# Decoder layer on eight cores: feed-forward two blocks behind the attention, keys staged by ScalarE, small products in column groups

## The edit

- Output projection and feed-forward of block n - 2 (before: n - 1) run with block n. `attnT` and `om` get two buffers. At the end the output projection of block 15 is put among the ticks of block 14's feed-forward, and block 15's feed-forward comes last.
- In the front, the output projection now comes ahead of V, and the transposes of its result ahead of gr/gv. The gate products (`gt`) stand among V instead of the output projection.
- The keys of masked blocks are staged by DMAs issued on ScalarE's queue (before: GpSimd's); the block rows come from a bf16 copy. Attention starts at tick 5 instead of 3 in these blocks.
- The last three slices of `w_ada` (9 to 11) are worked off in block 1 instead of block 0; the casts of the feed-forward weights are spread over blocks 0 to 2.
- `kn`/`qn` (squared norms), `gg` (gate-down) and `am` (adaLN) write four groups of 32 PSUM rows by turns; the operands behind them are padded to 128 rows.

```diff
+LAG = 2
@@ Plan
-        for n in range(self.nb + 1):
+        for n in range(self.nb + LAG):
             self.front(n)
             self.ticks(n)
@@ front: order of the items
-        here, prev = n < self.nb, n > 0
-        f, T, b = n - 1, n % self.nblk, n // self.nblk
+        here, f = n < self.nb, n - LAG
+        prev = 0 <= f < self.nb - 1
...
         if prev:
             for ch in range(2):
                 s = self.wslot(("out", ch))
                 for tt in range(NT):
                     self.group("op", f, ch * 4 + tt, s)
...
+            s = self.vslot if n == 0 else self.wslot(("in", 2576, 512))
+            for i in range(4):
+                self.group("V", n, i, s)
+                if n:
+                    self.otr(n - 1, i)
+                if prev:
+                    add(("xs", f, 1, i))
...
+                if masks and i:
+                    self.gt(n, T, i - 1)
...
+        if prev:
+            self.tp(f, 1, 0, None)
+            self.tp(f, 1, 1, None)
         if here:
...
             for i in range(4):
                 self.group("gr", n, i, sr)
...
                 self.group("gv", n, i, sv)
...
-            if prev:
-                self.tp(f, 1, 0, None)
-                self.tp(f, 1, 1, None)
@@ ticks
-        u0 = 3 if T >= 2 else 0
+        u0 = 5 if T >= 2 else 0
+        if here and T >= 2:
+            add(("kst", n))
...
+            if late and t > 32 and t % 2 and t < 49:
...
+                self.group("op", f + 1, i, oslot, "L")
@@ GpSimd's queue: staging goes, casts wait for later points
-                for pr in range(4):
-                    for c in range(g % nblk + 1):
-                        if pr:
-                            sc_done(e, g, pr - 1, c)
-                        ks = slice(c * TB, (c + 1) * TB)
-                        e.dma_start(out=kst[0][0:64, ks], in_=Kt[0:64, pr, ks]).then_inc(kst_in[c], 16)
-                        e.dma_start(out=kst[1][64:128, ks], in_=Kt[64:128, pr, ks]).then_inc(kst_in[c], 16)
@@ ScalarE
+            def stage(e, pr, c):
+                ks = slice(c * TB, (c + 1) * TB)
+                e.dma_start(out=kst[0][0:64, ks], in_=Kt[0:64, pr, ks]).then_inc(kst_in[c], 16)
+                e.dma_start(out=kst[1][64:128, ks], in_=Kt[64:128, pr, ks]).then_inc(kst_in[c], 16)
+                elif kind == "kst":
+                    g = it[1]
+                    ready(e, ("qk", g, 3))
...
+                    e.dma_start(out=kst[0][64:128, :], in_=wb_hot.ap()[:, :]).then_inc(hot_in, 16)
+                    e.dma_start(out=kst[1][0:64, :], in_=wb_hot.ap()[:, :]).then_inc(hot_in, 16)
+                    freed(e, ("K", g, 3))
+                    for c in range(g % nblk + 1):
+                        stage(e, 0, c)
@@ ScalarE, after the exponentials of one step
+                    if g % nblk >= 2 and kt % 4 == 3 and pr < 3:
+                        stage(e, pr + 1, kt // 4)
@@ TensorE: column groups
-                            r0 = 64 * (kc % 2)
-                            mm = e.matmul(ps[k][r0:r0 + 4, cols], lhsT=cactT[:, kc * 4:kc * 4 + 4], rhs=w[:, kc, :], start=(kc < 2), stop=(kc >= 6))
+                            r0 = 32 * (kc % 4)
+                            mm = e.matmul(ps[k][r0:r0 + 32, cols], lhsT=cactT[:, kc, :], rhs=w[:, kc, :], start=(kc < 4), stop=(kc >= 4))
@@
-                        mm = e.matmul(ps[k][0:16, :], lhsT=wgg[:, kc, :], rhs=hT[0][:, kc, :], start=(kc == 0), stop=(kc == 7))
+                        r0 = 32 * (kc % 4)
+                        mm = e.matmul(ps[k][r0:r0 + 32, :], lhsT=wgg[:, kc, :], rhs=hT[0][:, kc, :], start=(kc < 4), stop=(kc >= 4))
@@
-                        mm = e.matmul(ps[k][0:8, :], lhsT=cb[:, 256 + pr * 8:264 + pr * 8], rhs=sq[:, pr, :], start=(pr == 0), stop=(pr == 3))
+                        mm = e.matmul(ps[k][32 * pr:32 * pr + 32, :], lhsT=cb[:, 256:288], rhs=sq[:, pr, :], start=True, stop=True)
@@ VectorE: the output projection has a scratch of its own
-                    e.tensor_tensor(out=rp[:], in0=ps[k][:, :], in1=gate_a[:, ch * 512:(ch + 1) * 512], op=ALU.mult).then_inc(free[k], 1)
+                    e.tensor_tensor(out=ro[:], in0=ps[k][:, :], in1=gate_a[:, ch * 512:(ch + 1) * 512], op=ALU.mult).then_inc(free[k], 1)
```

More of the change, by code:

```diff
@@ L99, in __init__ @@
         self.wlast = {}
-        self.rings = {"A": [4, 5, 6, 0, 1, 2, 3, 7], "F": [4, 5], "G": [6, 7]}
-        self.turn = {"A": 0, "F": 0, "G": 0}
+        self.rings = {"A": [4, 5, 6, 0, 1, 2, 3, 7], "F": [4, 5], "G": [6, 7], "L": [0, 1, 2, 3]}
+        self.turn = {"A": 0, "F": 0, "G": 0, "L": 0}
+        self.loads = 0
+        self.nload = {}
         self.step = 0
@@ L143, in __init__, with load @@
             self.items.append(("so", self.nb - 1, tt))
+    def load(self, kind, m, tt):
+        self.loads += tt == 0
+        self.nload[kind, m] = 16 * self.loads
+        self.items.append((kind, m, tt))
     def bank(self, key, k, filled=True):
@@ L204, in front @@
         add = self.items.append
-        here, prev = n < self.nb, n > 0
-        f, T, b = n - 1, n % self.nblk, n // self.nblk
+        here, f = n < self.nb, n - LAG
+        prev = 0 <= f < self.nb - 1
+        T, b = n % self.nblk, n // self.nblk
+        masks = here and T >= 2
         self.turn["A"] = 0
@@ L233, in front @@
             add(("sqq", n))
-            s = self.vslot if n == 0 else self.wslot(("in", 2576, 512))
-            for i in range(4):
-                self.group("V", n, i, s)
-                if prev:
[L238 to L244, removed]
+            if n == 1:
+                self.am(9)
+                self.ada(8)
+        else:
+            if n == self.nb:
+                for i in range(4):
+                    self.otr(n - 1, i)
+            for i in range(4):
+                add(("fin", f - 1, i))
+        if f > 0:
+            for tt in range(NT):
+                add(("so", f - 1, tt))
         if prev and f % self.nblk == 0:
@@ L262, in front @@
                         add(("st", f, 1, tt))
-                    elif gts:
-                        self.gt(n, T, gts.pop(0))
-                    if ch == 0 and tt == 0 and here:
+                    if here and ch == 0 and tt == 1:
                         self.gz(n)
[L267 to L273, removed]
-            add(("rs", f, 1))
+            add(("rs", f, 1))
+        elif here:
+            self.gz(n)
+        if here:
+            self.take(("qn", n), "A")
+            add(("qn", n))
+            s = self.vslot if n == 0 else self.wslot(("in", 2576, 512))
+            for i in range(4):
+                self.group("V", n, i, s)
+                if n:
+                    self.otr(n - 1, i)
+                if prev:
+                    add(("xs", f, 1, i))
+                if i == 0:
+                    add(("bnd", n))
+                    add(("bnd8", n))
+                if masks and i:
+                    self.gt(n, T, i - 1)
+                if i in (1, 3):
+                    add(("gz2" if i == 1 else "gz3", n))
+            if n == 0:
+                sq = self.wslot(("in", 0, 512))
+                self.am(4)
+            if n == 1:
+                self.am(10)
+                self.ada(9)
+        elif prev:
             for tt in range(NT):
                 add(("xs", f, 1, tt))
[L277 to L280, removed]
+        if prev:
+            self.tp(f, 1, 0, None)
+            self.tp(f, 1, 1, None)
         if here:
@@ L286, in front @@
                 self.group("gr", n, i, sr)
+                if masks and i == 0:
+                    self.gt(n, T, 3)
                 self.group("gv", n, i, sv)
                 add(("gr2", n, i))
-                if i == 0 and T >= 2:
+                if i == 1:
+                    self.take(("bb", n), "A")
+                    add(("bb", n))
+                if i == 3 and masks:
                     self.take(("mt", n), "A")
                     add(("mt", n))
[L292 to L296, removed]
             if n == 0:
@@ L308, in front @@
                 self.ada(5)
[L309 to L316, removed]
     def gz(self, n):
@@ L329, in ticks @@
         add = self.items.append
-        here, prev = n < self.nb, n > 0
-        f, T = n - 1, n % self.nblk
+        f, T = n - LAG, n % self.nblk
+        here, prev, late = n < self.nb, f >= 0, n == self.nb + LAG - 2
         units = self.moba(T, n) if here else []
         nu = len(units)
-        u0 = 3 if T >= 2 else 0
-        rest = []
-        for t in range(64):
[L337 to L340, removed]
+        u0 = 5 if T >= 2 else 0
+        if here and T >= 2:
+            add(("kst", n))
+        if late:
+            for tt in range(NT):
+                self.load("xr", f + 1, tt)
+        for t in range(64):
+            if (n, t) in ((0, 20), (0, 50), (1, 20)):
+                j = {(0, 20): 7, (0, 50): 8, (1, 20): 11}[n, t]
+                self.am(j, 4)
+                self.ada(j - 1, 5)
+            if n == 1 and t == 40:
```

(83 more changed lines are left out.)

147 lines of the change are left out of this document (70 added, 77 removed).

## The computation

```python
def reference(x, c, ...):                      # x (32, 2048, 1024), one layer
    ada = silu(c) @ w_ada + b_ada              # six rows of 1024 per sequence
    shift_a, scale_a, gate_a, shift_m, scale_m, gate_m = jnp.split(ada, 6, axis=-1)
    h = modulate(rmsnorm(x, g_mix), shift_a, scale_a)
    gq, gk, gv, gr, gg, mq, mk, mv = jnp.split(h @ w_in, IN_SPLITS, axis=-1)
    log_a = log_sigmoid(gg @ w_gla_gate + b_gla_gate) / 16      # gg is 16 wide
    o_gla = rmsnorm(gla_mixer(gq, gk, gv, log_a)) * silu(gr)    # 4 heads, 64 x 128 state
    o_moba = moba_mixer(mq, mk, mv, rel_bias)  # 8 heads of 64: softmax over the own key block
                                               # of 256 and the top 3 earlier ones
    x = x + gate_a * (concat(o_gla, o_moba) @ w_out)
    h = modulate(rmsnorm(x, g_mlp), shift_m, scale_m)
    x = x + gate_m * (square(relu(h @ w_ff1)) @ w_ff2)          # 1024 -> 4096 -> 1024
    return rmsnorm(x, g_final)
```

## Where the time went without the edit

| | |
|---|---|
| time, median of 3 (range) | 4018.82 us (3834.46 to 4148.77) |
| the profiled execution's own time | 3840.18 us |
| its span, slowest core (all cores) | 3838.3 us (3811.3 to 3838.3) |
| TensorE busy (matmuls) | 3501.8 us, 91% |
| ScalarE busy | 2004.2 us, 52% |
| VectorE busy | 1727.7 us, 45% |
| DMA moved | 582.21 MB, mean 152 GB/s |
| chain that ended last | PE 73%, DVE 9%, DMA 7%, issue 5%, ACT 5% |
| TensorE waits for ScalarE's s_Pt before scores (L1105) | 33.3 us in 61 waits |
| feed-forward matmuls in the chain, 480 to 520 us | 14 in 3.02 us |
| one small DMA's issue on SyncE (L731, at 3.30 us) | 0.44 us |

### Profiler output for the unedited kernel

The page is one execution under the profiler, slowest core; times in us unless marked ns, Lnnn a source line. Parts: engine busy times, 40 slices in busy tenths (PEclk is TensorE's granted clock), DMA queues, the critical chain, the costliest instruction groups (busy, mean ns, idle before and its releaser), DMA issues.

```text
span 3838.3 us, 70592 instructions; the slowest of 8 cores (3811.3 to 3838.3 us)
## 1 busy us (share of the span) xinstructions
PE 3501.8 (91%) x21814; PEld 1716.2 (45%) x21814; DVE 1727.7 (45%) x3947; ACT 2004.2 (52%) x3962; POOL 156.0 (4%) x291
## 2 busy tenths in 40 slices
PE   5868698989999998999999998998999999998978
PEld 2334344534444444544544444444544454444533
DVE  1324245363463545364363536355363636336332
ACT  1435346556553645655553645656653555655621
POOL 1000000001000000001000000001000000100000
PEclk7769899999999999999999999999999999999989
DMA  9998953444546354453445445453455545363344
GB/s 214 204 195 151 169 184 103 151 154 128 164 125 205 110 174 134 144 165 98 154 154 163 158 149 164 142 168 107 132 164 165 165 144 165 112 196 105 112 140 133
DMA packets 484737, 582.21 MB, mean 152 GB/s; under 512 B 16559, under 2 KB 449023, under 8 KB 484388
## 3 DMA queue, kind: packets, MB, share of 16 engines
q1 hardware_dynamic: 446612, 529.64, 44.3%
q0 software_dynamic: 37776, 48.07, 8.2%
HBM read 553.36 MB, written 61.87 MB: 160 GB/s over the span
## 4 chain that ended last, share of the span: by engine, by line
PE 73%; DVE 9%; DMA 7%; issue 5%; ACT 5%; DVEq 0%; POOL 0%; ACTq 0%; SPq 0%; POOLq 0%
PE ps L995 23%; PE ps L952 20%; PE ps L938 9%; PE ps L1105 6%; PE ps L961 4%; PE ps L1117 3%; DMA s_wslot<-wb 2%; DVE s_rp L1497 2%; DMA s_hT<-s_Kt 2%; PE ps L981 2%; PE ps L926 2%; DVE s_x L1503 1%; DMA s_x<-w_ada 1%; ACT s_on L1300 1%; PE ps L899 1%
## 5 line engine op out<-in xcount | busy, mean ns | idle before, releaser
L1321 ACT ACTIVATE s_Pt<-ps,s_nbias 128x512 bf16<-128x512 f32 (+3 forms) x1280 | 729.7, 621 | 634.7 <-PE ps L1105 549.4
L952 PE MATMUL ps<-s_hT,s_wslot 128*128 128x512 bf16 x4096 | 991.7, 384 | 39.2 <-DMA s_wslot<-wb 35.5
L995 PE MATMUL ps<-s_wslot,s_arena 128*128 128x512 bf16 x4096 | 939.2, 380 | 9.1 <-DMA s_wslot<-wb 9.1
L995 PEld LDWEIGHTS ps<-s_wslot,s_arena 128*128 128x128 bf16 x4096 | 380.1, 98 | 419.5 <-issue 12.1
L952 PEld LDWEIGHTS ps<-s_hT,s_wslot 128*128 128x128 bf16 x4096 | 372.0, 99 | 429.2 <-issue 73.1
L1610 DVE TENSOR_TENSOR s_arena<-s_arena 128x512 bf16<-128x512 bf16 x512 | 217.6, 425 | 611.1 <-ACT s_arena L1331 602.6
L1331 ACT ACTIVATE s_arena<-ps 128x512 bf16<-128x512 f32 x448 | 266.8, 597 | 319.7 <-PE ps L952 318.6
L938 PE MATMUL ps<-s_hT,s_wslot 128*128 128x512 bf16 x1536 | 365.7, 401 | 9.9 <-ACT s_hT L1201 5.9
L961 PE MATMUL ps<-s_wslot,s_hT 128*128 128x512 bf16 x1536 | 349.6, 381 | 24.8 <-DMA s_wslot<-wb_in 13.8
L1105 PE MATMUL ps<-s_Qa,s_hT 128*128 128x512 bf16 (+3 forms) x896 | 255.4, 361 | 61.3 <-DMA s_hT<-s_Kt 31.0
L1587 DVE TENSOR_TENSOR s_Pt<-s_Pt,s_Mown 128x256 bf16<-128x256 bf16 (+1 forms) x512 | 130.8, 258 | 372.4 <-ACT s_Pt L1321 359.2
(11 more groups left out here) (185 smaller groups left out, 3353.2 us busy)
## 6 DMA issues: line engine op xcount, KB each, us to landing
s_wslot<-wb SPq DMA_DIRECT2D x256, 1024.0 KB, 5.7
s_wslot<-wb_in SPq DMA_DIRECT2D x93, 1024.0 KB, 6.0
s_R<-x SPq DMA_DIRECT2D x128, 512.0 KB, 9.2
s_wslot<-wb_out SPq DMA_DIRECT2D x32, 1024.0 KB, 8.9
out<-s_x SPq DMA_DIRECT2D x60, 512.0 KB, 5.9
wb<-w_ff POOLq DMA_DIRECT2D x16, 1024.0 KB, 43.0
s_hT<-s_Kt POOLq DMA_DIRECT2D x224, 64.0 KB, 3.3
s_arena<-w_ada SPq DMA_DIRECT2D x4, 2048.0 KB, 25.2
```

The source lines that it names most:

```text
L952: mm = e.matmul(ps[k][:, :], lhsT=wv(sl)[:, kc, c0:c0 + 128], rhs=hT[1][:, kc, :], start=(kc == 0), stop=(kc == 7), skip_group_check=True)
L995: mm = e.matmul(ps[k][:, :], lhsT=uT[:, fc, tt * 128:(tt + 1) * 128], rhs=wv(sl)[:, fl, :], start=(fc == 0), stop=(fc == 31), skip_group_c ...
L1321: e.activation(out=Pt[:, (2 * st + par) % NPT, lo:TB], in_=ps[k][:, lo:TB], func=AF.Exp, bias=nbias[:, h:h + 1], scale=1.0).then_inc(free[ ...
```

## Forecast, written ahead of the run

TensorE was taken to bound the kernel (3501.8 us of 3838.3 busy), except at the start, where DMA engines are full. Terms: 58 + 45 + 41 - 30 = 114 us, from 3840 to 3726 us, range 3640 to 3850.

## Timing with the edit

The edit cost 1.4% of the run time.

The changed kernel takes 1.0142 times as long as the kernel before (95% interval 1.0112 to 1.0172): 3887.58 to 3907.35 us where the kernel before takes 3834.46 to 3842.83. The profiled executions span 3892.5 and 3838.3 us.

What follows compares the result with a forecast made beforehand.

Steps and rivals of the forecast that it cites:

- the second of the sum: Each block's front: transposes waiting for s_t (39.2 us) and scores for staged keys (31.0 us); 45 of these 70 us saved.
- the first of the sum: Start: block 0's feed-forward runs beside block 2, attention fills the casts' time; weight waits of 58 us should nearly go.
- attention without filler: Start: block 1's attention now runs without filler, but in a stretch the DMA bounds anyway; no cost put in the sum.
- the moved feed-forward streams densely: End of kernel: the same feed-forward work moves there and streams densely; no cost put in the sum.
- Column groups (41 us expected): Key/query norms and gate-down product: 256 small matmuls at 0.216 us lose three quarters if groups overlap, 41 us saved.
- ScalarE's queue (30 us charged): Eight blocks with densest exponentials: 224 key and 16 block-row loads take some 106 us of queue; 30 us charged.
- the way to slower that I had named: Masked blocks: ScalarE falls behind, score matmuls wait, start's clock stays low; about 3930 us; slower by over 2%: 0.09.

## Afterwards

### Why the prediction was wrong

**The outcome and its main cause.** The kernel became 1.4% slower because the new order of the front puts TensorE behind two things that are not ready. The output projection's weights are loaded from SyncE's queue behind four stores that wait for VectorE; with the stores moved behind the load, and nothing else, the kernel went from 1.0142 to 1.0045 of the time before. The gate products come two matmul groups after the product that feeds them, while ScalarE has some 4 us of squarings ahead of the copy between; with them two groups later as well it went to 0.9942. So two misplaced items cost 2.0% of the time, some 77 us, and made a slower kernel of one that is otherwise 0.6% faster. They explain the sign. They do not explain the whole miss of 168 us (114 us less forecast, 54 us more in the traces): with both mended the kernel takes some 22 us less than before, and not 114.

**The step that failed in the fronts** was the second of the sum, with the silence beside it: "The transposes now stand behind the V groups, the keys are staged earlier and attention starts at tick 5; I count 45 of these 70 us, since part will return as waits for other producers". What I had counted as a part came back whole, and more: the output projection took V's place right behind the key and query projections, and I did not ask whether its weights and the gate's inputs were there by then. They were not: 69.6 us of waits for its weights, where the kernel before had none. Transposes: 60.6 us before (39.2 and 21.4), 63.0 after; they gained nothing. Keys: the wait of 31.0 us went. The twelve blocks in the middle, where this term should have paid, took 2673.0 us for 2653.5.

**The step that failed at the start** was the first of the sum: the feed-forward waits for weights, 58 us in all, "should nearly go" once it runs a block later. Ahead of block 3 nothing was gained; with the same work in it, this part took 3.8 us longer (651.6 us for 647.8). The waits did not go. Ahead of block 3 those for feed-forward and projection weights were 43.5 us before (20.6 + 9.1 for the feed-forward, 13.8 for a projection) and 43.5 us after (10.7 and 32.8): the projections of blocks 1 and 2 now stood where the feed-forward had stood. The other 14.9 us of my 58 were at the end of the kernel, where the lag removes nothing. And attention without filler, which I had put at nothing, showed its own waits for ScalarE: 16.4 us in block 0, where ScalarE stood 19.75 us at a load of the next block's input ahead of the exponentials, and 14.0 us in block 1. From the first key products of the blocks, blocks 0 and 1 were 20.7 us shorter, the moved work allowed for (392.2 us for 537.3 - 124.4), and block 2, with one feed-forward in both kernels, was 24.5 us longer (259.4 for 234.9). The DMA engines fell from 0.97 to 0.74 busy between 420 and 480 us, and TensorE still worked on only 46.36 of 60 us. No run separates the casts' new places from the lag, so how the start's loss divides between them stays open.

**The end (nothing expected, 31 us lost).** I held that the moved feed-forward streams densely. It does, but there are now two drained fronts in a row, with waits of 14.94 and 17.84 us behind the same stores, where the kernel before had one of 14.9 us. With the stores moved behind the loads, the part from block 15 on took 543.7 us instead of 567.9, so these stores made 24 of the 31 us.

**Column groups (41 us expected).** The mechanism was right. Alone they gave 0.9921, some 30 us (21 to 40). Four 512-column products went from 1.03 to 0.40 us. The Trainium skill, page "TensorEngine Tiling (Array Packing)", section "When to Use Tiling", gives a left operand 32 wide four-fold column tiling; the traces agree as far as 33.7 us busy becoming 13.0, a factor of 2.6, and 30.3 becoming 9.8, a factor of 3.1.

**ScalarE's queue (30 us charged).** Added to the column groups at a lag of one block, the staging moved the ratio from 0.9921 to 0.9947, about 10 us with overlapping intervals. One issue took 0.60 us on ScalarE, and not the 0.44 us that I had taken from SyncE. Not the exponentials suffered, as I had thought (from 600 us on the scores waited 28.7 us for them in the changed kernel and 30.3 before, so the way to slower that I had named did not come about), but one copy of the linear attention, behind 8 to 10 issues of 0.60 us: 32.4 us of waits in exchange for some 31 us for staged keys. The Trainium skill, page "DMA: Bandwidth & Descriptors", section "Issuing engines are not separate DMA queues", says that issuing from several engines saves only the sequencer's time; here that time was spent on the engine that had less of it to give.

**The lag itself** gained nothing. With the old order of the front and the same groups and staging, two blocks of lag (with the casts, the adaLN slices and the start of attention as changed) gave 1.0021 and one block 0.9947: 0.7% lost, which the traces put ahead of block 3 (660.2 us for 642.0, little above the scatter of that part). With the new order and both items mended, two blocks gave 0.9942, the middle twelve blocks falling from 2635.5 to 2616.0 us; no run has that order at a lag of one block. That I forecast 114 us came from adding waits, each as if nothing stood behind it.

### What to carry to other kernels

When items of an in-order plan change places, list for each consumer that moves forward what it needs, and look in the old trace when each of these was ready: its weights' issue, and every copy in between, with what stands ahead of them in their own queue. Put a store that waits for a late producer behind the loads that don't. A wait that is taken away is worth only what the next one behind it leaves; run the removal before counting it.

### What the runs showed of the hardware

- A wait of about 4 us in front of a dense stretch can also cost clock: behind one of 4.24 us the granted clock was 0.66 for 5 us. The output projection's matmuls in the changed kernel, from 1400 to 2100 us (duration ns, least, median and most):

```profile
L1011 PE MATMUL ps<-s_wslot,s_attnT x192: 376/379/631, 1562.6 to 2031.6; 128*128 128x512 bf16 x192
```

  The kernel before had 376/379/390 for the same. The mean granted clock of the slowest core is 0.941 after and 0.953 before; if all of it is one of the levels 1.2 and 2.4 GHz, I estimate from these means and the spans 459 and 361 us at the lower one. 98 us more at half clock is up to 49 us of matmuls, so part of the loss is not in the idle time.
- A small DMA's issue takes 0.60 us on ScalarE, and ten in a row hold its queue for over 6 us, although one lands 3.9 us after its issue (median of 224).
- VectorE's scans being late by a few microseconds reached TensorE through a third engine, at 119.6 us in all: the in-order queue of ScalarE joined two chains that share no data.
